# Memory keys, cross keys and cross values moved around the transposes of three norms; the memory norm moved behind the value projection

## The edit

- memkv: its squares, scaling, transposes and drain stand behind the projections v and gates of the first block; only mk 0 and mk 1 are multiplied there, both split, and then the value product.
- mem: mk 2 (plain) stands before its transposes and mk 3 (plain) behind them; mq 0 is now split.
- mem2: loaded, scaled and transposed during the memory queries (between mq 2 and mq 3) instead of behind z 1 in the second block.
- ffn: cross keys 0 before its transposes, cross keys 1 behind; up 0 is now split.
- mix2: the two row tiles of the cross values (plain) before and behind; both need both units of xv; ug0 is now split.
- The eight matmuls of line 1925 before mem, ffn and mix2 are gone; the cross values no longer stand one by one between the steps of the triangular inverse and of the chunk recurrence.
- The cross keys have a tensor of their own where the scratch of the squares was; the squares write to spare places.

```
-WHOLE = ("q0", ("mk", 0), ("mq", 0), ("up", 0), "ug0", ("xq", 0), ("m1", 0))
+WHOLE = ("q0", ("mk", 2), ("mk", 3), ("xq", 0), ("m1", 0))
-WARM_BEFORE = {"mem": 8, "ffn": 8, "mix2": 8, "cross": 2, "mlp": 2}
+WARM_BEFORE = {"cross": 2, "mlp": 2}
...
-    for product in ("mk", "mv", "out", "mq", "wo"):
-        units += [(product, c) for c in (MIX_ORDER if product == "out" else range(4))]
+    units += [("mk", 0), ("mk", 1)] + [("mv", c) for c in range(4)] + [("out", c) for c in MIX_ORDER]
+    units += [("mq", 0), ("mk", 2), ("mk", 3)] + [("mq", c) for c in range(1, 4)] + [("wo", c) for c in range(4)]
+    units += [("up", 0), ("xk", 0), ("xk", 1)]
...
-    units += ["ug0", "ug1", "cq", "ck", "ab"] + [("qkv", i) for i in range(6)] + [("z", 0), ("z", 1)]
-    units += [("xk", 0), ("xk", 1), ("xv", 0), ("xv", 1)] + [("out2", i) for i in MIX_ORDER]
+    units += ["ug0", ("xv", 0), ("xv", 1), "ug1", "cq", "ck", "ab"] + [("qkv", i) for i in range(6)] + [("z", 0), ("z", 1)]
+    units += [("out2", i) for i in MIX_ORDER]
```

ScalarE, around the norm of mix2:

```
             post_squares("down", "down_post")
+            next_squares("mix2", 4)
+            drain_cross_values(0)
+            high_rows("mix2")
+            high_parts(upto("ug0"))
+            drain_cross_values(1)
             high_parts(upto("ug1"))
-            next_squares("mix2", 4)
-            high_rows("mix2")
```

TensorE:

```
+            def mem_keys_tile(name, source):
+                ps = open_tile(name)
+                pe.wait_ge(*loaded(name))
+                mem_keys(ps, name, source, range(2 * KD)).then_inc(tile_full, 1)
+
+            def cross_values(t):
+                ps = open_tile(("cross_v", t))
+                for i in range(2):
+                    pe.wait_ge(*loaded(("xv", i)))
+                    for kk in range(4):
+                        ins = pe.matmul(ps[:, :], mixT[:, 4 * i + kk, P * t:P * t + P], weights(("xv", i), 4, 512)[:, kk, :],
+                                        start=(i == 0 and kk == 0), stop=(i == 1 and kk == 3))
+                ins.then_inc(tile_full, 1)
...
             split_product("out", MIX_ORDER)
 
+            drained_norm("memkv")
+            mem_keys_tile(("mk", 2), hT)
             norm_T("mem", 4)
-            drained_norm("mem")
-            pair_of_chunks(("mq", 0), ("mq", 0))
+            mem_keys_tile(("mk", 3), hT)
             rows_split("mem")
-            for c in range(1, 4):
+            for c in range(4):
+                if c == 3:
+                    norm_T("mem2", 6)
                 split_pair(("mq", c), "mem")
...
             split_product("wo", range(4))
 
-            norm_T("ffn", 6)
-            drained_norm("ffn")
+            drained_norm("mem2")
+            mem_keys_tile(("xk", 0), mixT)
+            norm_T("ffn", 8)
+            mem_keys_tile(("xk", 1), mixT)
...
-            norm_T("mix2", 8)
-            drained_norm("mix2")
-            pair_of_chunks(("ug0",), "ug0")
+            cross_values(0)
+            norm_T("mix2", 10)
+            cross_values(1)
             rows_split("mix2")
+            split_pair(("ug0",), "mix2", "ug0")
...
-            norm_T("mem2", 10)
-            drained_norm("mem2")
-            pair_of_chunks(("xk", 0), ("xk", 0))
             row_sum("l")
...
-            pair_of_chunks(("xk", 1), ("xk", 1))
             for i in range(4):
                 row_all("l", i)
```

More of the change, by code:

```diff
@@ L157 @@
 TOPK_ROUNDS = DSA_TOPK // 8
-WARM_BEFORE = {"mem": 8, "ffn": 8, "mix2": 8, "cross": 2, "mlp": 2}
+WARM_BEFORE = {"cross": 2, "mlp": 2}
 MLP_LAG = 2
 MEM_DIM = D // MEM_HEADS
-STATS = [(n, t) for n in ("mix", "memkv", "out_post", "mem", "wo_post", "ffn", "down_post", "mix2", "mem2", "cross", "mlp") for t in range(TT)] + [
+STATS = [(n, t) for n in ("mix", "memkv", "out_post", "mem", "mem2", "wo_post", "ffn", "down_post", "mix2", "cross", "mlp") for t in range(TT)] + [
     ("sgu", t) for t in range(TT)]
@@ L175, in plan @@
     norm("mix")
-    tiles.extend((n,) for n in ("q0", "q1", "bias_row", "kcvc", "kskw", "vsvw", "gates", "pool", "u", "v", "cmp_h", "cmp_kv"))
+    tiles.extend((n,) for n in ("q0", "q1", "bias_row", "kcvc", "kskw", "vsvw", "gates", "pool", "u", "v"))
+    norm("memkv")
+    tiles.extend((("cmp_h",), ("cmp_kv",)))
     for t in range(TT):
@@ L180, in plan @@
     tiles.extend((("pool_out",), ("sgu_out",)))
-    norm("memkv")
-    tiles.extend(("mk", c) for c in range(4))
+    tiles.extend(("mk", c) for c in range(2))
     tiles.extend(("cmp_pT", t) for t in range(TT))
     tiles.extend(("pT", t, h) for h in range(HEADS) for t in range(TT))
+    tiles.append(("mk", 2))
     norm("mem")
-    tiles.extend(("mq", c) for c in range(4))
+    tiles.append(("mk", 3))
+    tiles.extend(("mq", c) for c in range(3))
+    norm("mem2")
+    tiles.append(("mq", 3))
     tiles.extend(("ms", t, hp) for t in range(TT) for hp in range(2))
@@ L189, in plan @@
     tiles.extend(("mo", c) for c in range(4))
+    tiles.append(("xk", 0))
     norm("ffn")
+    tiles.append(("xk", 1))
     tiles.extend(("up", j) for j in range(FFN_PAIRS))
+    tiles.append(("cross_v", 0))
     norm("mix2")
+    tiles.append(("cross_v", 1))
     tiles.extend((n,) for n in ("ug0", "ug1", "cq", "ck", "abw", "ab", "dq", "dqi", "dk"))
@@ L198, in plan @@
     tiles.extend((("z", 0), ("ln_mean",), ("z", 1)))
-    norm("mem2")
-    tiles.extend((("xk", 0), ("row_sum", "l")))
+    tiles.append(("row_sum", "l"))
     tiles.extend(("dl", t, par) for t in range(TT) for par in range(2))
-    tiles.extend((("ln_var",), ("xk", 1)))
+    tiles.append(("ln_var",))
     tiles.extend(("row_all", "l", i) for i in range(4))
@@ L246, in plan @@
     fills = []
-    for product in ("mv", "o", "out", "wo", "down", "xv", "out2", "xwo", "m2"):
-        fills += [(product, i) for i in range(2 if product in ("o", "xv") else 4)]
+    for product in ("mv", "o", "out", "wo", "down", "out2", "xwo", "m2"):
+        fills += [(product, i) for i in range(2 if product == "o" else 4)]
     return tiles, units, fills
@@ L270, in block_kernel @@
         post_gain = sb("post_gain", [P, D])
-        junk = sb("act_junk", [P, D])
+        xkT = sb("cross_keys", [P, 4, SEQ])
         stats = sb("stats", [P, 2 * NSTAT])
@@ L507, in block_kernel @@
         vm = cut(18432, TT, D)
+        norm_target = {"mem": cut(24576, KD, SEQ), "mem2": mixT}
         hots = cut(16384, DIST_COLS)
@@ L625, in stat @@
             return stats[:, c:c + 1]
-        hT_free = {"mix": None, "memkv": full(("v",)), "mem": acc_filled(("mv", 3)), "ffn": full(("mq", 3))}
-        hT_free.update({"mix2": full(("up", FFN_PAIRS - 1)), "mem2": full(("z", 1)), "cross": acc_filled(("xv", 1)),
-                        "mlp": full(("xq", 1))})
+        hT_free = {"mix": None, "memkv": full(("gates",)), "mem": acc_filled(("mv", 3)), "mem2": acc_filled(("out", 3)), "ffn": full(("mk", 3)),
+                   "mix2": None, "cross": full(("abw",)), "mlp": full(("xq", 1))}
         LAST_OF_UNIT = {u: full((u,)) for u in ("q0", "q1", "kcvc", "kskw", "vsvw", "gates", "pool", "u", "v")}
@@ L633, in block_kernel @@
         LAST_OF_UNIT.update({u: full(u) for u in units if u in TILE})
+        LAST_OF_UNIT.update({("xv", c): full(("cross_v", 1)) for c in range(2)})
         LAST_OF_UNIT.update({u: full((u,)) for u in ("cq", "ck", "ug0", "ug1")})
@@ L646, in block_kernel @@
             if last_unit[product] == u:
-                LAST_OF_UNIT[u] = acc_filled((product, 1 if product == "xv" else 3))
+                LAST_OF_UNIT[u] = acc_filled((product, 3))
             else:
@@ L774, in _ @@
                                pattern=[[0, 4], [1, P]], channel_multiplier=-1).then_inc(masked_ws, 1)
+            for t in range(TT):
+                rstd(("memkv", t), False)
             link(pool.memset(pool_b[:, :, 0:16], 0.0))
@@ L797, in _ @@
             for name in STATS:
-                if name[0] in ("mem2", "cross", "mlp"):
+                if name[0] in ("cross", "mlp"):
                     continue
-                if name[0] not in ("mix", "sgu"):
+                if name[0] not in ("mix", "memkv", "sgu"):
                     rstd(name, name[0].endswith("_post"))
@@ L803, in _ @@
                     load_post_gain(1 if name[0] == "mem" else 2)
-            for t in range(TT):
-                rstd(("mem2", t), False)
             dw = parc("conv_dw").rearrange("p (c w) -> p c w", c=2)
@@ L878, in square @@
                     act.wait_ge(squares, STATI[name])
+                spare = cut(0, D) if name[0] in ("out_post", "mem") else hT.rearrange("p k t -> p (k t)")
                 for j, v in enumerate(views):
-                    ins = act.activation(junk[:, 0:v.shape[-1]], v, ACT.Square, accum_out=stat(name, j))
+                    ins = act.activation(spare[:, 0:v.shape[-1]], v, ACT.Square, accum_out=stat(name, j))
                     if j < len(views) - 1:
@@ L908, in high_rows @@
                         act.activation(act_s[stage][0][:, 4 * half:4 * half + 4, P * t:P * t + P],
```

(114 more changed lines are left out.)

15 lines of the change are left out of this document (3 added, 12 removed).

## The computation

```
# first block
x = x + rms_norm(mix, mix_norm_post)            # mix: product "out"
h = rms_norm(x, mem_norm_pre)                   # stage "mem"
m = rms_norm(mem, mem_norm_kv)                  # stage "memkv"
x = x + rms_norm(memory_attention(h, m, w_mq, w_mk, w_mv, w_mo), mem_norm_post)
h = rms_norm(x, ffn_norm_pre)                   # stage "ffn"
x = x + rms_norm(conv_ffn(h, w_up, conv_w, conv_b, w_down), ffn_norm_post)
# second block
mem_n = rms_norm_2(mem_2, norm_mem)             # stage "mem2"
proj = rms_norm_2(x, norm_mix) @ w_in           # stage "mix2": qkv, z, gates, cq, ck, ug
y_a, y_b, y_c = gdn_mixer(...), dsa_mixer(...), conv_mixer(...)
x = x + concatenate([y_a, y_b, y_c]) @ w_out    # product "out2"
# cross attention: q from the norm "cross", k and v from mem_n
kv = mem_n @ wkv        # [256, 1024]: cross keys (xk) and cross values (xv)
```

## Where the time went without the edit

| what | value |
| --- | --- |
| median of the runs | 981.41 us |
| the profiled execution: its own time, and the span of its trace | 982.29 us, 980.2 us |
| TensorE busy | 916.4 us, 93% |
| VectorE busy | 573.1 us, 58% |
| ScalarE busy | 410.6 us, 42% |
| share of the chain that ended last | TensorE 82%, VectorE 12%, ScalarE 2% |
| mean granted TensorE clock | 0.956 of full speed |

### Profiler output for the unedited kernel

The page is one execution under the profiler, slowest core; times in us unless marked ns, Lnnn a source line. Parts: engine busy times, 40 slices in busy tenths (PEclk is TensorE's granted clock), DMA queues, the critical chain, the costliest instruction groups (busy, mean ns, idle before and its releaser), DMA issues.

```text
span 980.2 us, 13592 instructions
## 1 busy us (share of the span) xinstructions
PE 916.4 (93%) x5638; PEld 795.7 (81%) x5638; DVE 573.1 (58%) x824; ACT 410.6 (42%) x583; POOL 131.0 (13%) x174
## 2 busy tenths in 40 slices
PE   6997998998999999999898888999998889999998
PEld 5995985777869999999697886678577779999997
DVE  4338457245458777776668983743364647545552
ACT  4338434324236544543436435312243427444440
POOL 0140000010010000000159870340000000000000
PEclk9997898999999999999998999799999799999999
DMA  8962453242328565554145341100162218656531
GB/s 288 286 191 86 173 172 97 76 148 89 129 67 277 197 212 173 184 203 130 43 131 164 94 130 44 43 1 1 43 215 98 74 64 291 203 178 199 182 129 43
DMA packets 92344, 136.00 MB, mean 139 GB/s; under 512 B 4435, under 2 KB 76763, under 8 KB 92028
## 3 DMA queue, kind: packets, MB, share of 16 engines
q1 hardware_dynamic: 90428, 129.88, 40.3%
q0 software_dynamic: 736, 2.63, 0.8%
q10 hardware_dynamic: 1120, 2.62, 0.8%
HBM read 133.54 MB, written 1.06 MB: 137 GB/s over the span
## 4 chain that ended last, share of the span: by engine, by line
PE 82%; DVE 12%; issue 2%; ACT 2%; POOL 1%; DMA 0%; SPq 0%; POOLq 0%; DVEq 0%
PE work L1967 32%; PE acc L1967 25%; PE work L1948 7%; PE work L2417 3%; DVE hT L1318 2%; PE acc L2451 1%; DVE arena L1607 1%; DVE split_extra_slot L1333 1%; ACT act_junk L880 1%; DVE split_operands L1333 1%; PE work L2345 1%; PE work L2080 1%; PE work L2354 1%; PE work L1954 1%; PE work L2214 1%
## 5 line engine op out<-in xcount | busy, mean ns | idle before, releaser
L1333 DVE TENSOR_TENSOR split_operands<-weight_ring,split_operands 128x2048 fp32r<-128x2048 f32 x72 | 165.8, 2305 | 90.0 <-ACT split_operands L900 89.6
L1967 PE MATMUL work<-split_operands 128*128 128x256 f32 x1680 | 208.0, 284 | 3.9 <-DVE split_operands L1333 3.9
L1967 PEld LDWEIGHTS work<-split_operands 128*128 128x128 f32 x1680 | 205.7, 193 | 6.1 <-issue 4.9
L1967 PE MATMUL acc<-split_operands 128*128 128x512 f32 x888 | 207.6, 390 | 0.0
L1967 PEld LDWEIGHTS acc<-split_operands 128*128 128x128 f32 x888 | 165.1, 188 | 33.8 <-DVE split_operands L1551 0.2
L900 ACT ACTIVATE split_operands<-weight_ring 128x2048 fp32r<-128x2048 f32 x72 | 137.5, 1911 | 102.5 <-PE acc L1967 49.3
L1967 PE MATMUL work<-split_operands,split_extra_slot 128*128 128x256 f32 x1152 | 145.5, 287 | 4.4 <-DVE split_extra_slot L1333 4.4
L1967 PEld LDWEIGHTS work<-split_operands,split_extra_slot 128*128 128x128 f32 x1152 | 142.8, 194 | 6.7 <-issue 5.8
L887 ACT ACTIVATE arena<-work 128x512 f32<-128x512 f32 (+1 forms) x69 | 38.6, 563 | 163.8 <-PE work L1967 83.4
L1333 DVE TENSOR_TENSOR split_extra_slot<-weight_ring,split_extra_slot 128x2048 fp32r<-128x2048 f32 x34 | 78.4, 2307 | 36.3 <-ACT split_extra_slot L900 35.8
L900 ACT ACTIVATE split_extra_slot<-weight_ring 128x2048 fp32r<-128x2048 f32 x34 | 65.0, 1910 | 47.1 <-PE work L1967 17.8
(11 more groups left out here) (291 smaller groups left out, 967.6 us busy)
## 6 DMA issues: line engine op xcount, KB each, us to landing
weight_ring<-in_mlp_w SPq DMA_DIRECT2D x32, 1024.0 KB, 5.6
weight_ring<-in_w_up SPq DMA_DIRECT2D x22, 1024.0 KB, 5.1
weight_ring<-in_w_in SPq DMA_DIRECT2D x20, 1024.0 KB, 5.9
weight_ring<-in_w_down SPq DMA_DIRECT2D x11, 1024.0 KB, 4.9
weight_ring<-in_w_out SPq DMA_DIRECT2D x8, 1024.0 KB, 4.8
weight_ring<-in_w_mk SPq DMA_DIRECT2D x4, 1024.0 KB, 6.1
weight_ring<-in_w_mv SPq DMA_DIRECT2D x4, 1024.0 KB, 6.2
weight_ring<-in_w_mq SPq DMA_DIRECT2D x4, 1024.0 KB, 5.7
```

What stands on the lines that cost most here:

```text
L1333: dve.tensor_tensor(slot[:, 1, :], weights(split_units[i], 2048), slot[:, 0, :], ALU.subtract).then_inc(low_ready, 1)
L1967: ins = pe.matmul(out, lhs(p), rhs(q), start=(start and n == 0), stop=(stop and n == 2))
```

## On the chip

Change in run time: +1.1%.

The changed kernel takes 992.12 us (median of 11 runs, 989.52 to 995.92) against 982.03 us for the kernel before (10 runs): ratio 1.0109, 95% interval 1.0088 to 1.0130. The change costs 10 to 11 us. The profiled execution took 993.86 us, with a span of 991.8 us.

A forecast was written before the change was run, and what follows sets the result against it. TensorE was taken to bound the kernel, idle around three norms. The terms -8.2 + 5.1 + 6.5 + 2 - 12.5 - 1.5 - 3 gave -11.6 us, so 969 us, range 959 to 977.

The forecast's parts named there:

- the four stages of points 1 to 3: First block's memory norm with mem2 transposes (-8.2, +2), ffn norm (+5.1), mix2 norm (+6.5), second block without key units (-12.5 us).
- Filling the gaps at the norms: Memory and ffn norms: plain units around the transposes fill TensorE's gaps, -8.2 us at memory, +5.1 at ffn.
- The memory norm with the cross memory's transposes behind it: First block's memory norm: 31.5 us before, 23.3 after, so -8.2; transposes of mem2 among the queries, +2 us.
- The ffn norm: Ffn norm, taken like the memory norm at full clock: 18.2 us before, 23.3 after, so +5.1.
- The mix2 norm: Mix2 norm: 20.8 us before, so +2.5, plus 4 us because ug1 waits for the slot of late-split ug0.
- The second block without its key units: Second block: mem2 norm and two key units go, 17.7 us of TensorE, of which -12.5 us counted.
- The memory-source norm moved forward: Earlier memkv norm in the first block: -3 us, since VectorE's score chain takes on its low parts.
- The cross values out of the recurrence: Inverse and recurrence: cross values stood in latencies, steps of 1.0 us that turn into waits; -1.5 us.
- its strongest way to a loss: ug1, cq, ck 5 us later each behind held slots, lower clock in inverse: about 984 us; over 2% slower: 0.03.

## Afterwards

### Why the prediction was wrong

The forecast was 969 us, 12 us faster (its sum of -11.6 us gives 969.8). The kernel is 10 to 11 us slower, at 992.1 us. The main causes are two, and each was undone alone. The first is the granted clock of TensorE lost in the chunk recurrence, once the cross values had left it: 13 to 14 us, for with nine unread matmuls put back there the changed kernel took 978.9 us. The second is the gelu of the compression layer, queued on ScalarE behind the split of a weight unit that was not loaded yet: 6 to 9 us, for with the gelu first it took 986.1 us. The forecast had these two steps at -1.5 and -3 us. With both undone the kernel took 973.5 us, ratio 0.993 to the kernel before, a gain of 6.9 us. That is within the forecast's range, but the rest of its sum was too good as well: -7.1 us were forecast for the four stages of points 1 to 3, and the traces give -4.4.

1. **Filling the gaps at the norms: right.** The memory norm with the cross memory's transposes behind it was counted at -6.2 us. From the end of the output product to the end of the last query unit, and with 11.5 us for two key units that moved there, the traces give 37.3 us before (191.1 to 228.4) and 41.1 after (186.9 to 228.0), so -7.7. A part of the difference is that the forecast took the 10.4 us up to the last transposes from the mix2 norm; at the memory norm it is 9.4. The ffn norm was counted at +5.1 (it takes in two cross key units) and came to about +4.1.

2. **The mix2 norm: the mechanism right, the size too small.** +6.5 was forecast, for the plain cross values and 4 us of waiting for ug1, the second split unit behind the norm. From the product's end to the gate product it is 39.6 us before (471.0 to 510.6) and 48.2 after (476.2 to 524.4), +8.6. The wait was 3.69 us, but the low clock that followed cost ug1 another 2.5 us (8.44 us for a unit of 5.9).

3. **The second block without its key units: the size too large.** Of 17.7 us of TensorE's time taken out (the cross memory's transposes and two key units), 12.5 were forecast as gain. From the end of z to the gate columns the traces give 29.6 us before and 20.2 after: 9.4. TensorE waits 3.28 us for ScalarE's squares, and its row sums take 5.19 us instead of 3.62, at a lower clock (0.75 in this stretch, 0.96 before).

4. **The memory-source norm moved forward: the step that failed first.** The forecast was -3 us, with only the low parts added to VectorE's chain. Up to the value product, with the two key units that left (11.5 us) and the first product's chance difference (2 us) taken out, the stretch is 6.6 us longer. The forecast named only the low parts on VectorE, and not the order of instructions on ScalarE: the high part of memory key unit 1 had been moved ahead of the gelu, and its weights could load only once the compression product had freed a ring slot. That put a load of 5.4 us and a split of 1.9 us between TensorE's product and its next one: 7.90 us of waiting for 0.65. The compression product itself took 10.62 us for 8.94, at a lower clock; that can't be put down to the change, since it took from 8.11 to 10.82 us in traces of kernels that are the same up to there. With the gelu moved back ahead of the high part the memory keys start at 98.1 us, where those of the kernel before started at 97.7; the first of them is split now and ends 2.3 us earlier (105.6 against 107.9), about the forecast -3.

5. **The cross values out of the recurrence: the step that failed worst.** They were taken as work that only filled waits, so that removing them would give 1.5 us. In the inverse that holds: gaps of 0.84 us stand in their place, the clock stays at 1.00, and 0.8 us is gained. In the recurrence they kept TensorE active, and without them the clock stays at its low level from about 686 us until after the output product has begun at 728 us (0.50 in every stretch from 688 to 732 us). The recurrence and the row sums behind it take 43.6 us for 32.3. The forecast did name a lower clock, as a part of its strongest way to a loss, but for the inverse and together with late weight units, and at 0.03 for a loss of over 2%. The trace of the kernel before had the sign: the clock falls right behind the inverse (0.53 from 684 to 686 us) and is back at 1.00 from 688 us on, with cross values standing between the steps.

Stages of the first 6 us of the recurrence, of the kernel before and of the changed kernel with nine unread matmuls; the granted clock is the number before the last two:

```profile
681.90:687.90 6.00, 6.00 (x27) 3.98 (x28) 1.03 (x2) 1.70 (x2) 0.00 (x0) 0.72 0.19 39
```

```profile
682.20:688.20 6.00, 5.95 (x27) 4.22 (x28) 1.21 (x2) 1.80 (x2) 0.00 (x0) 0.72 0.00 0
```

Both are at 0.72 here and at 0.95 over the whole stretch, so both recover. The changed kernel has such a dip too (0.64 in its first 6 us) and stays down, at 0.52 over the stretch. The Trainium skill, page "TensorE: Matmul & The Clock Gate", section "The HAM clock gate", says of the clock that "the default state is throttled, and activity releases the throttle"; read so, matmuls whose results nobody reads should serve as well as useful ones, and here the traces agree (0.95 with either, 0.52 with none).

One difference is not shown to be part of the change: the first product took 9.38 us in the changed kernel's trace and 7.14 in that of before. Among the six experiments, none of which touches that place, it was 7.14 in three and 8.7 to 9.4 in three. It makes the spans of single traces differ by 2 us; what it does to the medians is not known.

So the 11.6 us between the two spans add up: +2.0 for the first product, +6.6 up to the value product, -7.7, +4.1, +8.6 and -9.4 for the stages of points 1 to 3, -0.8 in the inverse, +11.3 in the recurrence, and -3.1 over all that is left, where nothing was followed up.

### What to carry to other kernels

Before work is taken out of a chain of short dependent steps, look at the granted clock there: filler that seems only to fill waits can still be what holds the clock, and here the price of losing it was a whole stretch of 43.6 us at 0.52. Move filler to where it saves a gap, but try what it costs to leave something, even unread matmuls, in the sparse stretch it came from: here that was worth 13 us. And when an instruction moves forward in an engine's program, follow what it waits for back to its source: here a split waited for a load, the load for a slot, and the slot for the very product whose result stood next in that engine's queue.

### What the runs showed of the hardware that was not expected

- The clock fell not in the inverse, with a gap of 0.84 us behind each level and TensorE 85% busy (1.00), but right behind it, in every one of the traces, with filler in the inverse or without (0.62 to 0.87 in the first 6 us of the recurrence).
- In the changed kernel it then stayed low for over 42 us although TensorE counted as busy for 78% of the stretch (34.06 of 43.6 us).
- Nine unread matmuls in the recurrence, of which nobody reads the result, made the same stretch shorter by 11.2 us, and the busy time too, by 4.05 us.
